# Block compression with exchanged operands: block columns loaded, weights moved, four output groups folded

### Which function is being tuned?

```python
def compress(t, pos, w1, w2):                 # t (b, 512, 64), w1 (2048, 256), w2 (256, 64)
    blocks = t[:, cmp_idx] + pos              # (b, 31, 32, 64)
    return jax.nn.gelu(blocks.reshape(b, n_cmp, CMP_LEN * d) @ w1) @ w2
kc = compress(k_c, pos_k, wk1, wk2)
vc = compress(v_c, pos_v, wv1, wv2)
```

### What does the change do?

In the first layer of the compression the operands change places. The 31 columns of blocks are now loaded as weights and 256 columns of the compression weights move past them. The eight pieces of a half go in turn to four groups of 32 output partitions, so each group sums a quarter of the products, in columns 0 to 255 of bank 7. ScalarE then copies that 128x256 result to `hgv` (`parts`), and TensorE multiplies it by a 0/1 matrix of 128x31 (`fold`), which adds the four groups and puts hidden units back on the partitions. Keys and values are folded separately. The second half for the values moves from unit 4 to unit 3.

```diff
 
 CONSTS_B = {"tri": (0, P), "neg_ones": (P, 2 * P), "mask01": (2 * P, 3 * P), "cover": (3 * P, 3 * P + 8),
             "imp_scale": (3 * P + 8, 3 * P + 40), "imp_add": (3 * P + 40, 3 * P + 72), "tri8": (3 * P + 72, 3 * P + 136),
-            "valid": (3 * P + 136, 3 * P + 140)}
-N_CONSTS_B = 3 * P + 140
+            "valid": (3 * P + 136, 3 * P + 140), "fold": (3 * P + 140, 3 * P + 172)}
+N_CONSTS_B = 3 * P + 172
 
 
 def load_constants_b(nc, A, M):
@@ -2110,7 +2110,8 @@
     ln, sp_, aw = M["sb_log"], M["sb_sp"], M["sb_w"]
     blocks_in, hidden, projected, lam_step, gelu = (S[x] for x in ("blocks_in", "hidden", "projected", "lam_step", "gelu"))
     xb, hg, hgv = M["xb"], M["hg"], M["hgv"]
-    cmp_placed, crossed, cleared = S["cmp_placed"], S["crossed"], S["sb_cleared"]
+    cmp_placed, crossed, cleared, parts_out, folded = (
+        S[x] for x in ("cmp_placed", "crossed", "sb_cleared", "parts_out", "folded"))
     base, mm_base, U = 12, 50, len(STICK_UNITS)
 
     def width(g):
@@ -2136,13 +2137,21 @@
                     pe.wait_ge(blocks_in.sem, blocks_in.at(layer, kv + 1))
                 pe.wait_ge(ring["full"][s], slot_full(ring, layer, base, kv))
                 for l8 in range(8):
-                    for m in range(2):
-                        cols = slice((2 * l8 + m) * UNIT, (2 * l8 + m + 1) * UNIT)
-                        at = CMP_PAD * (2 * kv + m)
-                        mm = nc.tensor.matmul(ps[:, 7, at:at + N_CMP], w[:, s, cols], xb[:, kv, 8 * s + l8, :],
-                                              start=(kv == 0 and s == 0 and l8 == 0 and m == 0), stop=(s == 1 and l8 == 7),
-                                              skip_group_check=True)
+                    group = CMP_PAD * (l8 % 4)
+                    mm = nc.tensor.matmul(ps[group:group + N_CMP, 7, 0:CMP_HID], xb[:, kv, 8 * s + l8, :],
+                                          w[:, s, CMP_HID * l8:CMP_HID * (l8 + 1)],
+                                          start=(s == 0 and l8 < 4), stop=(s == 1 and l8 >= 4), skip_group_check=True)
                 mm.then_inc(mm_done.sem, 1)
+
+            def fold(kv):
+
+
+                pe.wait_ge(parts_out.sem, parts_out.at(layer, kv + 1))
+                pass_waits(pe, S)
+                for m in range(2):
+                    at = CMP_HID + CMP_PAD * (2 * kv + m)
+                    mm = nc.tensor.matmul(ps[:, 7, at:at + N_CMP], hgv[:, m, :], M["fold"][:, 0:N_CMP], start=True, stop=True)
+                mm.then_inc(folded.sem, 1)
 
             def z_term(g):
                 it, st = STICK_UNITS[g]
@@ -2198,8 +2207,12 @@
                     z_term(g + 2)
                 if g >= 1:
                     mix(g - 1)
-                if g in (2, 4):
-                    compress(1, g // 2 - 1)
+                if g == 1:
+                    fold(0)
+                if g in (2, 3):
+                    compress(1, g - 2)
+                if g == 5:
+                    fold(1)
             w2k, w2v = col("w2k"), col("w2v")
 
             pe.wait_ge(hidden.sem, hidden.at(layer, 1))
@@ -2227,6 +2240,16 @@
 
                 act.wait_ge(logit.sem, logit.at(layer, g + 1))
                 nc.scalar.activation(aw[:, g % 2, :, 0:width(g)], pair(g), ACT.Exp).then_inc(weight.sem, 1)
+
+            def parts(kv):
+
+
+                act.wait_ge(mm_done.sem, mm_done.at(layer, mm_base + 2 * (kv + 1)))
+                if kv:
+
+                    act.wait_ge(folded.sem, folded.at(layer, kv))
+                nc.scalar.activation(hgv[:, :, :].rearrange("p m c -> p (m c)"), ps[:, 7, 0:CMP_HID],
+                                     ACT.Copy).then_inc(parts_out.sem, 1)
 
             load_ln_and_exp(nc, act)
 
@@ -2243,6 +2266,8 @@
                     log_term(g)
                 if g >= 1:
                     weights(g - 1)
+                if g in (1, 5):
+                    parts(g // 4)
 
             act.wait_ge(gelu.sem, gelu.at(layer, 4))
             u_, e_ = (M[x][:, :].rearrange("p (n c) -> p n c", n=4)[:, :, 0:N_CMP] for x in ("gelu_u", "gelu_e"))
@@ -2311,11 +2336,11 @@
                     nc.vector.tensor_copy(y[:, Y_SB, :], ps[:, 6, :]).then_inc(stored.sem, 1)
 
             nc.vector.memset(hg[:, :, N_CMP:CMP_PAD], 0.0)
+            nc.vector.memset(M["v_cmp"][:, :, :], 0.0).then_inc(cleared.sem, 1)
+
+            dve.wait_ge(folded.sem, folded.at(layer, 2))
             nc.vector.memset(hgv[:, :, :], 0.0).then_inc(cleared.sem, 1)
-            nc.vector.memset(M["v_cmp"][:, :, :], 0.0).then_inc(cleared.sem, 1)
-
-            dve.wait_ge(mm_done.sem, mm_done.at(layer, mm_base + 4))
-            raw = ps[:, 7, 0:P].rearrange("p (n c) -> p n c", n=4)[:, :, 0:N_CMP]
+            raw = ps[:, 7, CMP_HID:CMP_HID + P].rearrange("p (n c) -> p n c", n=4)[:, :, 0:N_CMP]
             flat = [M[x][:, :].rearrange("p (n c) -> p n c", n=4)[:, :, 0:N_CMP] for x in ("gelu_u", "gelu_e", "gelu_x")]
             u_, e_, x_ = flat
             nc.vector.tensor_copy(x_, raw).then_inc(gelu.sem, 1)
@@ -2970,7 +2995,7 @@
             psum_free=signal("psum_free_b", 8 + 4), up_free=signal("up_free", 4 + 32), down_free=signal("down_free", 2 + 16),
             pj_high=signal("pj_high", 16), pj_low=signal("pj_low", len(L_SPLIT)), pj_tm=signal("pj_tm", 16),
             blocks_in=signal("blocks_in", 2), hidden=signal("hidden", 1), projected=signal("projected", 1),
-            lam_step=signal("lam_step", 5), gelu=signal("gelu", 7), cmp_placed=signal("cmp_placed", 1),
+            lam_step=signal("lam_step", 5), gelu=signal("gelu", 7), cmp_placed=signal("cmp_placed", 1), parts_out=signal("parts_out", 2), folded=signal("folded", 2),
             crossed=signal("crossed", 1), sb_cleared=signal("sb_cleared", 2),
             sb_z=signal("sb_z", 8), sb_bounded=signal("sb_bounded", 8), sb_ln=signal("sb_ln", 16), sb_softplus=signal("sb_softplus", 16),
             sb_logit=signal("sb_logit", 8), sb_weight=signal("sb_weight", 8), sb_mixed=signal("sb_mixed", 8),
@@ -3094,6 +3119,7 @@
     valid = np.ones((P, 4))
     valid[:CMP_LEN - 1, 0] = 0
     out["valid"] = valid
+    out["fold"] = np.where((p % CMP_PAD == np.arange(CMP_PAD)[None, :]) & (p % CMP_PAD < N_CMP), 1, 0)
     pick_m, pick_sel, pick_g = np.zeros((P, P)), np.zeros((P, TB)), np.zeros((P, 6, P))
     pick_half = np.zeros((P, P))
     for half in range(2):

```

### Where does the old version spend its time?

One profiled execution on the slowest core, in us unless ns is written; L12 is line 12 of the kernel. 1 busy time (PEld: TensorE's weight loads), 2 busy tenths in 40 slices (PEclk: granted clock), 3 DMA queues, 4 the chain that ended last, 5 costly groups with the idle time before them and its releaser, 6 DMA issues. The chain is left out here.

```text
span 3189.3 us, 48320 instructions
## 1 busy us (share of the span) xinstructions
PE 2917.1 (91%) x18362; PEld 2513.4 (79%) x18362; DVE 1445.4 (45%) x2292; ACT 1070.5 (34%) x1482; POOL 235.5 (7%) x206
## 2 busy tenths in 40 slices
PE   7897899989899789989898888999989888899998
PEld 6886899988897789989788545788868864578886
DVE  3732477722663267762332454433433245443342
ACT  3234434322233443322322233432332223343232
POOL 1000300010100120001100012000010001200000
PEclk9988999999998899999898788999999878899999
DMA  3200322222220132222321001223223200022322
GB/s 129 85 22 14 125 92 79 84 82 72 85 77 4 40 126 92 81 80 89 117 104 67 27 1 40 80 92 105 93 87 104 80 27 1 22 84 92 102 96 105
DMA packets 44799, 238.08 MB, mean 75 GB/s; under 512 B 4894, under 2 KB 14750, under 8 KB 21360
## 3 DMA queue, kind: packets, MB, share of 16 engines
q1 hardware_dynamic: 34976, 223.04, 20.3%
q10 hardware_dynamic: 9680, 13.16, 1.2%
HBM read 234.03 MB, written 11.59 MB: 77 GB/s over the span
## 5 line engine op out<-in xcount | busy, mean ns | idle before, releaser
L156 PE MATMUL psum<-u_up_a_hi,w_a_hi 128*128 128x264 f32 x1408 | 378.3, 289 | 19.2 <-DVE u_up_a_lo L1702 15.8
L157 PE MATMUL psum<-u_up_a_lo,w_a_hi 128*128 128x264 f32 x1408 | 374.2, 286 | 0.0
L147 DVE TENSOR_TENSOR w_mlp_b_lo<-ring,w_mlp_b_hi 128x1024 fp32r<-128x1024 f32 x128 | 156.8, 1225 | 332.7 <-ACT w_mlp_b_hi L140 332.7
L147 DVE TENSOR_TENSOR w_a_lo<-ring,w_a_hi 128x1024 fp32r<-128x1024 f32 x150 | 183.9, 1227 | 245.0 <-ACT w_a_hi L140 242.6
L156 PEld LDWEIGHTS psum<-u_up_a_hi,w_a_hi 128*128 128x128 f32 x1408 | 266.0, 189 | 27.0 <-DVE u_up_a_lo L1702 19.6
L159 PE MATMUL psum<-u_up_a_hi,w_a_lo 128*128 128x264 f32 x1408 | 286.8, 285 | 0.0
L157 PEld LDWEIGHTS psum<-u_up_a_lo,w_a_hi 128*128 128x128 f32 x1408 | 265.5, 189 | 0.3
L140 ACT ACTIVATE w_a_hi<-ring 128x1024 fp32r<-128x1024 f32 x150 | 158.3, 1057 | 313.4 <-PE psum L159 308.0
L140 ACT ACTIVATE w_mlp_b_hi<-ring 128x1024 fp32r<-128x1024 f32 x128 | 136.1, 1064 | 301.5 <-PE psum L159 300.7
L159 PEld LDWEIGHTS psum<-u_up_a_hi,w_a_lo 128*128 128x128 f32 x1408 | 220.2, 189 | 0.0
L156 PE MATMUL psum<-u_up_b_hi,w_mlp_b_hi 128*128 128x512 f32 x512 | 201.5, 394 | 9.7 <-DVE u_up_b_lo L586 9.7
(11 more groups left out here) (414 smaller groups left out, 6638.3 us busy)
## 6 DMA issues: line engine op xcount, KB each, us to landing
ring<-in_wup SPq DMA_DIRECT2D x44, 1024.0 KB, 4.7
ring<-in_wup_b SPq DMA_DIRECT2D x32, 1024.0 KB, 4.8
ring<-in_wdown_b SPq DMA_DIRECT2D x32, 1024.0 KB, 4.8
ring<-in_win SPq DMA_DIRECT2D x22, 1024.0 KB, 4.8
ring<-in_wdown SPq DMA_DIRECT2D x32, 704.0 KB, 4.1
ring<-in_win_b SPq DMA_DIRECT2D x12, 1024.0 KB, 4.9
near_copies<-near_rows ACTq DMA_DIRECT2D x2, 4608.0 KB
ring<-in_wout SPq DMA_DIRECT2D x8, 1024.0 KB, 4.7
```

Source lines behind the costliest of these rows:

```text
L147: nc.vector.tensor_tensor(W["lo"][:, buf, 0:n], W["tiles"][:, slot, at:at + n], W["hi"][:, buf, 0:n].bitcast(F32), ALU.subtract).then_inc( ...
L156: nc.tensor.matmul(out[c], a_hi, b_hi, start=start, stop=False)
L157: nc.tensor.matmul(out[c], a_hi, b_lo, start=False, stop=False)
```

### What were the times without the change?

| | before |
|---|---|
| median of 3 runs | 3185.42 us (3185.02 to 3190.41) |
| the profiled execution, its own time | 3191.14 us |
| span of the profiled execution | 3189.3 us |
| mean granted TensorE clock | 0.929 of full speed |
| TensorE matmul busy | 2917.1 us (91%) |
| TensorE weight load busy | 2513.4 us (79%) |
| VectorE busy | 1445.4 us (45%) |
| ScalarE busy | 1070.5 us (34%) |
| passes of the compression (line L2142) in both layers | 256, median 400 ns |

### What was expected?

A chain through TensorE, VectorE and ScalarE, with the compression in it, was taken as the bound. 3185.4 - 29 (direct saving) + 2 (copy and fold) + 5 (clock) gave about 3163 us, range 3154 to 3175.

### What happened to the run time?

New time over old: 0.9878, so faster.

| | before | after |
|---|---|---|
| median | 3185.24 us (3185.02 to 3190.41, 4 runs) | 3145.91 us (3141.25 to 3150.19, 4 runs) |
| ratio after / before | | 0.9878, 95% interval 0.9861 to 0.9895 |
| profiled execution, its own time / span | 3191.14 / 3189.3 us | 3146.72 / 3144.9 us |
| mean granted TensorE clock | 0.929 | 0.936 |

The change saves 39.3 us by the medians, 1.2%. The forecast was 3163 us, a saving of 22 us, with 3154 as the low end.

The account below looks back on a forecast made before the run.

Parts of the forecast that it names:

- Place and bound: Compression stands in a TensorE, VectorE, ScalarE chain; about 12 us of its first stretch, 3 us of the next half are waiting.
- Overlap: Compression passes into four column groups run side by side: first stretch 3.3 us at 0.52, some 4 with gaps; later half 1 to 2.
- The whole gain is the overlap.: First stretch of compression: its 32 new passes one after another would need 13 us at clock 0.52, no gain.
- The sum of the direct saving: On the path: about 9.5 us at the first stretch, 2.5 us at each later half; 29 us in both layers.
- The added copy and fold: ScalarE copy (about 0.4 us) and four short fold passes, twice a layer, mostly in waiting time: 1 us a layer added.
- The clock: A less busy TensorE may get the low clock for more of this stage: 2 to 3 us a layer added.
- The other side: Four 31-column groups do not overlap, moved weights take the old time, copy, fold and clock add: 3191 us; chance of slower 0.04.

### Why was the prediction wrong, and what was right?

**Main cause.** The change shortens the time that the block compression holds TensorE from 43.9 to 10.8 us over both layers, most of it on the chain through the stage, which fell from 160.3 to 121.1 us in the profiled executions; the kernel fell from 3185.2 to 3145.9 us. Two things do it. Passes into four column groups run side by side: the changed kernel with all pieces in one group took 3166.6 us, with four 3145.9, and the 16 passes of a later half fell from 3.64 to 1.07 us. And the old passes of 31 columns ran the first stretch (both halves for the keys, 13.26 us) at a granted clock of 0.52: the old kernel with 124 columns in the same passes had that stretch at 9.00 us and its stage at 140.2 us instead of 160.3. In the traces each is worth about half: 160.3 us before, 140.7 with one group, 121.1 with four (and 121.8 with two). (The whole kernel with 124 columns took 3169.1 us, about 10 us less than before on its chip, so how much of the 20 us of clock every execution has is open.)

**Place and bound.** The forecast said that TensorE, VectorE and ScalarE form a chain there, that the compression stands in it, and that 12 us of the first stretch and about 3 us of a later half are waiting. This was right: before, the logits of unit 0 started at 1730.34, 12.3 us after their mask, and those of unit 3 at 1754.20, 3.05 us after theirs.

**Overlap.** Two column halves had been seen side by side, and from that the forecast took four groups to overlap. Right: it gave 4 us for the first stretch at low clock and 1 to 2 us for a half; measured were 3.04 and 3.46 us, and 1.07. The Trainium skill, page "TensorEngine Tiling (Array Packing)", section "Performance Considerations", names this very exchange, with 4x column tiling where 32 columns are streamed. The runs agree in kind: four groups made 16 passes 3.64 / 1.07 = 3.4 times as fast as one.

**"The whole gain is the overlap."** This step was wrong. The forecast had the 32 new passes of the first stretch take 13 us one after another, at the 0.52 of the old ones, and so no gain without the groups. With all pieces in one group they took 8.78 us, at clocks of 0.60 and then 0.94, and the kernel saved 19 of the 39 us.

**The sum of the direct saving.** The forecast had 29 us in both layers. From the starts of the logits in the traces: the first logits move by 10.1 and 10.3 us, the first later half is worth 2.9 and 1.9 us, the other 3.0 and 2.3 us (mix of unit 4 to logits of unit 5: 5.30 us before and 2.28 after in the first layer). That is 30.5 us. Right.

**The added copy and fold.** Counted as 2 us; none shows. Both copies run on an idle ScalarE (0.38 us each), and after each of the four folds TensorE still waits for a mask, 1.12 us in one case and 1.81 us in the others.

**The clock: this step failed.** "A less busy TensorE may also be granted the low clock for more of this stage" was counted as 5 us lost, without a row that showed it. No such loss came. Behind the first stretch the clock rose from 0.73 to 0.89 in the first layer and stayed at 0.81 in the second. The other matmuls of the stage kept TensorE busy 7 us less in the first layer and 1 us less in the second (67.7 minus 22.5 of compression, against 44.6 minus 5.2 and 1.3 of fold; the second layer alike). What the stage saved beyond the direct saving, 39.2 - 30.5 = 8.7 us (7.1 and 1.6 in the two layers), fits this, so it is put down to the clock. The swing from 5 lost to 8.7 gained is 13.7 us of the 17 us by which the forecast missed; with the 2 us that copy and fold did not cost and 1.5 us of direct saving it is all there. Most of the 8.7 us rests on the first layer of one execution of the old kernel (3191.1 us, 6 above its median); how often that layer is so is open.

**What misled.** The trace of the old kernel had TensorE busy for 13.00 of 13.00 us in the first stretch, at a clock of 0.52. The forecast carried the 0.52 over to the new passes as if it belonged to that place. With 124 columns moved per pass the clock there was 0.50 for 3.4 us and 1.00 for the other 5.6, after the same idle time (2.87 us against 2.86). So the low clock belonged to the passes that the change removes.

**The other side.** That groups of 31 columns would not overlap, at 3191 us, did not happen. Even without any overlap the kernel would have been faster than before, as the kernel with all pieces in one group shows, at 3166.6 us.

### What carries over to other kernels?

Where few columns move past a large load, try the operands exchanged and the pieces spread over column groups; a copy and a 0/1 matmul that add the groups up cost nothing here, since they fell where the engines waited anyway. Before pricing a TensorE stretch that is busy all along, read its granted clock: if it stays low while the engine has no gap, the passes themselves may hold it low, and then removing them also pays in the work around them. Taking a long stretch out of a stage left the clock of the rest as it was in one layer and raised it in the other. Where no row supports a clock term, give it a range with both signs. And the mean clock of a stage rises by itself when a slow stretch leaves it, so compare the clock of the part that stays.

### What did the runs show that was not expected?

- As many passes with the same loads, at equal busy time, can be granted different clocks: 64 passes with 128x128 loads took 13.26 us with 31 moving columns and 9.00 us with 124. Widening them fourfold with other numbers, work that nobody needs, made the stage 20 us shorter in the profiled executions. Passes of 31 columns are not always at the low clock, though: in the second layer of the old kernel both later halves, 32 of them in 3.76 us each, ran at 1.00.
- Two column groups gave a stage of 59.4 and 62.4 us, as short as four (59.5 and 61.6), though their compression was 2 us longer in a first stretch: the granted clock was 0.94 and 0.89 against 0.88 and 0.81. In these traces TensorE had back in clock what it lost in time. The kernel with two groups was still 10 us slower by the medians (3156.2 against 3145.9), and in the traces that difference lies in the attention stage behind.
- The attention stage after this one, which the change does not touch, took between 166.3 and 174.3 us in the traces of all seven kernels, at clocks of 0.84 and 0.80 at the ends. One execution of a kernel of this kind cannot show a difference of a few us outside the stage that was changed.
